# Scores of two attentions from rounded and rest parts of queries and keys

## The chip, the cores and the metric

The kernel runs on one core of a Trainium2 chip. The metric is the device time of one execution in microseconds (us), the median of several runs. The engines of the core are named as in the profile: PE is TensorE (the matmuls), PEld its weight loads, DVE is VectorE, ACT is ScalarE, POOL is GpSimd and SP is SyncE, which issues most transfers.

## What is computed

Two transformer blocks follow each other on one sequence of 256 tokens and 1024 channels. The first holds a gated feed-forward part, a stick-breaking attention with a second branch beside it, and another feed-forward part. The second block has two layers, each an attention and a squared-ReLU feed-forward part; these two attentions ("moba" and "fox" in the code, the second and third attention of the program) are what the change is about. With 256 tokens, moba has one block of keys, so both are causal softmax attentions over 16 heads of 64 channels, with a bias added to the scores:

```python
# moba, own block: distance penalty by head
s_own = (jnp.einsum('bhcd,bhkd->bhck', qc, k_own) * scale - slopes * dist_own)
s_own = jnp.where(dist_own >= 0, s_own, NEG_INF)
p_own = jax.nn.softmax(s_own, axis=-1)
# fox, blocks of 128 queries: forget gates, c is a running sum by head
sc = (jnp.einsum('bhqd,bhkd->bhqk', qb, k) * scale + cq[..., None] - c[:, :, None, :])
sc = jnp.where(kpos[None, :] <= tq[:, None], sc, NEG_INF)
p = jax.nn.softmax(sc, axis=-1)
return jnp.einsum('bhqk,bhkd->bhqd', p, v)
```

All inputs and outputs are float32.

## The kernel before, in words

Each engine runs a program of its own, written out by hand in order; semaphores tie them together, and nothing reorders them. Weights come in 448 units of up to 128x1024 through SP's queue into six buffers `raw`. ACT makes a rounded copy of each unit, `w_hi`, in the type fp32r (helper `hi`, L620), and DVE the rest, `w_lo` = raw - w_hi, also fp32r (helper `lo`, L972). Activations have such parts too (`xt_hi`, `xt_lo` and others). A projection then is three matmuls of fp32r operands, hi by hi, lo by hi and hi by lo, added in a bank of PSUM (helper `three`, L1454), in place of one matmul of fp32 operands.

Inside the attentions the small products are matmuls of plain fp32 operands. An attention works on 8 pairs of heads; the two heads of a pair lie in partitions 0 to 63 and 64 to 127. For each pair:

- PE projects queries and keys (`project`, 24 matmuls of 128x256 each) into two banks;
- DVE takes them out, times the rows' inverse roots, as `qt` (`q_evac`, L1105) and `kt` (`k_evac`, L1110), fp32, two buffers each;
- PE makes the scores (`scores`): for each head 128 queries by 128 keys (L1669) and 128 queries by 256 keys (L1671), four matmuls in all, the two heads in turn;
- DVE adds the bias and takes the row extremes (`first_part`, L1120, L1122), ACT takes the exponential (L719), DVE normalizes (L1140), PE transposes (`middle`, L1694), ACT copies the turned weights out (L745), and PE multiplies with the values (`weighted`, L1711, L1715).

A steady turn (`cycle(c, pr, e)`) has on PE: transposes of pair pr, weighted sum of pair pr-1, scores of pair pr+1, and the projection of pair pr+2. On DVE: `first_part`, `y_part`, `second_part`, `q_evac`, `lo(c+2)`, `k_evac`, `lo(c+3)`. On ACT: `second_part`, `y_part`, `first_part`, `hi(c+2)`, `hi(c+3)`. The first two pairs of an attention stand outside of this loop. The scores of pair 0 stand within the projection of the values, after its first unit (`first_scores`); those of pair 1 are in turn 0, with no weighted sum ahead of them. For moba, DVE stands there as `lo(b+8)`, `q_evac`, `k_evac`, `lo(b+9)`, `first_part(0)`; for fox the gates' cumulative sum lies between `q_evac` and `k_evac`, and `lo(b+9)` to `lo(b+11)` follow.

The stick-breaking attention uses the same functions; the change leaves its steps as they are.

Of the kernel before, what the change touches and what calls it, by code (L numbers as in the profile page):

```python
# [68 lines left out]
def att_sems(extra):  # L69
# [6 lines left out]
         "wm_done": HEADS}  # L76
SOFT = {"bias_done": HEADS, "sm_done": HEADS, "p_done": HEADS, "rs_done": HEADS, "pn_done": HEADS}

# [64 lines left out]
def two_blocks(nc, x_in, ff1_norm, ff1_w_gate, ff1_w_up, ff1_w_down, mix_norm, w_in, b_gate, gmlp_ln_g,  # L143
# [4 lines left out]
    with ctx:  # L148
# [57 lines left out]
        xq_hi = sb("xq_hi", [P, KT, S], F32R, scope=two)  # L206
        xq_lo = sb("xq_lo", [P, KT, S], F32R, scope=two)
        dist = sb("dist", [P, 3 * P], scope=two)
        nslope = sb("nslope", [P, HEADS], scope=two)
# [18 lines left out]
        def y_bank(phase, pr):  # L228
# [12 lines left out]
            "abs_done", "exp_done", "ln_done", "sp_done", "spm_done", "w_done", "wm_done",  # L241
            "y_ready", "y_hi", "y_lo", "bias_done", "sm_done", "p_done", "rs_done", "pn_done",
            "pj_done", "gelu_done", "gate_done", "bn_done", "bna_done", "lns_done", "lnr_done",
# [362 lines left out]
        def _(act):  # L606
# [94 lines left out]
            def attention(phase, soft, turn_b, stats):  # L701
# [11 lines left out]
                def first_part(pr, e):  # L713
# [13 lines left out]
                    if not soft:  # L727
# [4 lines left out]
                        for h in range(2):  # L732
                            act.wait_ge(s["exp_done"], own + 2 * pr + h + 1)
                            act.activation(work[0][:, h, 0:3 * P], work[0][:, h, 0:3 * P], ACT.Ln, bias=1.0)\
                                .then_inc(s["ln_done"], 1)

                def second_part(pr, e):
                    if pr:

                        act.wait_ge(s["y_ready"], at(phase, "y_ready") + pr)  # L740
                    for h in range(2):

                        act.wait_ge(s["r_ready"], hp + 2 * pr + h + 1)
                        src = t_bank[h] if soft else bank[4 + 2 * e + h]
                        act.activation(work[2][:, h, 0:3 * P], src[:, 0:3 * P], ACT.Copy if soft else ACT.Exp)\  # L745
                            .then_inc(s["w_done"], 1)
# [5 lines left out]
                def cycle(c, pr, e):  # L752

                    if soft:
                        second_part(pr, e)
                        if pr:
                            y_part(pr - 1)
                        first_part(pr + 1, 1 - e)
                        hi(c + 2)
                    else:  # L760
                        first_part(pr + 1, 1 - e)
                        second_part(pr, e)
                        hi(c + 2)
                        if pr:
                            y_part(pr - 1)
                    hi(c + 3)

                act.preload_act_table_set("natural_log_exp_and_others")
# [11 lines left out]
                if phase == "fox":  # L780
# [9 lines left out]
                    act.activation(fe, fe, ACT.Ln, bias=1.0).then_inc(s["fln_done"], 1)  # L790
                    for u in (8, 9, 10, 11):
                        hi(b + u)
                    first_part(0, 0)
                else:
# [5 lines left out]
                    row_of_roots()  # L800
                    hi(b + 9)
                    first_part(0, 0)
                    hi(b + 10)
                    hi(b + 11)
                values(1)
                for u in (12, 13):
                    hi(b + u)
                for pr in range(PAIRS - 2):
# [155 lines left out]
        def _(dve):  # L964
# [133 lines left out]
            def attention(phase, kind, turn_b, stats):  # L1098
# [9 lines left out]
                def k_evac(c, e, src=k_bank):  # L1108
                    consumed(dve, c + 1)
                    dve.tensor_tensor(kt[:, e, :], src[:, 0:S], rbc[:], ALU.mult).then_inc(s["kt_done"], 1)  # L1110

                def first_part(pr):
                    if kind == "stick":
# [34 lines left out]
                def cycle(c, pr, e):  # L1148

                    first_part(pr + 1)  # L1150
                    if kind != "stick" and pr:
                        y_part(pr - 1)
                    second_part(pr + 1)
                    q_evac(c, e)
                    lo(c + 2)
                    if kind == "stick" and pr:
                        y_part(pr - 1)
                    k_evac(c, e)
                    lo(c + 3)

# [8 lines left out]
                if kind == "fox":  # L1169
# [18 lines left out]
                    k_evac(b + 4, 0, bank[3])  # L1188
                    for u in (9, 10, 11):
                        lo(b + u)  # L1190
                else:
# [4 lines left out]
                    k_evac(b + 4, 0, bank[3])  # L1196
                    lo(b + 9)
                first_part(0)
                if kind != "fox":
# [7 lines left out]
                if kind == "fox":  # L1207
                    lo(b + 12)
                k_evac(b + 10, 1)
                lo(b + 13)  # L1210
                for pr in range(PAIRS - 2):
# [235 lines left out]
        def _(pe):  # L1447
# [176 lines left out]
            def attention(phase, kind, turn_phase, turn_b, fill):  # L1624
# [26 lines left out]

                def scores(pr, e):
                    pe.wait_ge(s["qt_done"], at(phase, "qt_done") + pr + 1)
                    pe.wait_ge(s["kt_done"], at(phase, "kt_done") + pr + 1)
# [4 lines left out]
                    if kind == "stick":  # L1659
# [3 lines left out]
                        for q, k, z in qk:  # L1663
                            pe.matmul(z[:, S:3 * P], k[:, P:S], q[:, P:S], start=False, stop=True,
                                      skip_group_check=True).then_inc(s["z_ready"], 1)
                        return

                    for q, k, z in qk:
                        pe.matmul(z[:, 0:P], q[:, 0:P], k[:, 0:P], start=True, stop=True)  # L1669
                    for h, (q, k, z) in enumerate(qk):  # L1670
                        ins = pe.matmul(z[:, P:3 * P], q[:, P:S], k[:, 0:S], start=False,  # L1671
                                        stop=True, skip_group_check=True)
                        ins.then_inc(s["z_ready"], 1)

# [285 lines left out]
```

## Time and profile before

| | |
|---|---|
| median of 3 runs | 1230.19 us (1230.16 to 1230.35) |
| the profiled execution, its own time | 1229.55 us |
| its span in the trace | 1227.8 us |
| granted TensorE clock, mean over the span | 0.999 |
| PE, DVE, ACT busy | 99%, 68%, 51% of the span |

The span runs from the first to the last instruction on the core; the time of the execution is 1.75 us more. Busy PE time is a union of instructions that overlap in a pipeline, so what one matmul costs in a stream is read from the distance of starts, not from its duration.

### The profile page before, as it was taken

To read this page: it belongs to the slowest core of one execution; us is meant where nothing else is said; L and a number is where in the kernel's file an instruction comes from. 1 tells how busy PE (TensorE), PEld (TensorE's weight loads), DVE (VectorE), ACT (ScalarE), POOL (GpSimd) and SP (SyncE) were. 2 spreads that over 40 slices of the span, in tenths; PEclk is the share of its full clock that TensorE was granted. 3 is DMA by queue.
4 is the path that set the end of the run, shared out by engine and by line. 5 is a ranking of instruction groups with operands and counts; after the bars stand their busy time and mean duration, and the time that the engine had idled before them with its cause. 6 is when DMAs were issued, how large, how long until landed. Compare 5 with 4: busy or idle time off the path is not lost.

```text
span 1227.8 us, 17592 instructions
## 1 busy us (share of the span) xinstructions
PE 1215.5 (99%) x6842; PEld 1036.1 (84%) x6842; DVE 836.0 (68%) x1277; ACT 628.1 (51%) x965; POOL 83.5 (7%) x180
## 2 busy tenths in 40 slices
PE   8999999999999999999999999999999999999998
PEld 7888888898888888888888988888888888888886
DVE  6977767454675568777776767865756676876754
ACT  5544446565553346444446656544446465744443
POOL 0000000121000001000003210000000540000000
PEclk9999999999999999999999999999999999999999
DMA  7756556543845455656655446866653655676640
GB/s 232 229 184 205 190 197 191 185 130 112 297 165 181 164 156 165 217 183 198 197 181 171 138 138 188 268 193 190 189 172 109 171 159 164 200 251 190 192 146 35
DMA packets 175195, 221.74 MB, mean 181 GB/s; under 512 B 9116, under 2 KB 103928, under 8 KB 175112
## 3 DMA queue, kind: packets, MB, share of 16 engines
q1 hardware_dynamic: 173784, 217.13, 56.2%
q0 software_dynamic: 880, 2.70, 0.8%
q8 instruction: 54, 0.88, 0.3%
q10 hardware_dynamic: 448, 0.79, 0.2%
q14 instruction: 29, 0.24, 0.1%
HBM read 219.52 MB, written 1.06 MB: 180 GB/s over the span
## 4 chain that ended last, share of the span: by engine, by line
PE 97%; DVE 1%; SPq 1%; ACT 1%; DMA 0%; issue 0%; ACTq 0%; DVEq 0%
PE bank L1454 56%; PE bank L1540 22%; PE bank L1547 11%; PE bank L1475 1%; PE bank L1711 1%; PE bank L1694 1%; PE bank L1671 1%; PE bank L1684 1%; PE bank L1669 1%; DVE w_lo L972 0%; PE bank L1715 0%; PE bank L1662 0%; SPq L306 0%; DMA raw<-in_ff_w_up 0%; PE bank L1688 0%; PE bank L1686 0%
## 5 line engine op out<-in xcount | busy, mean ns | idle before, releaser
L972 DVE TENSOR_TENSOR w_lo<-raw,w_hi 128x1024 fp32r<-128x1024 f32 (+1 forms) x448 | 491.6, 1120 | 200.3 <-ACT w_hi L620 199.6
L620 ACT ACTIVATE w_hi<-raw 128x1024 fp32r<-128x1024 f32 (+1 forms) x448 | 422.6, 972 | 273.3 <-PE bank L1547 138.9
L1540 PE MATMUL bank<-xt,w_hi 128*128 128x512 f32 x1216 | 321.7, 397 | 1.3 <-ACT w_hi L620 1.3
L1540 PEld LDWEIGHTS bank<-xt,w_hi 128*128 128x128 f32 x1216 | 214.9, 189 | 38.8 <-ACT w_hi L620 1.7
L1547 PEld LDWEIGHTS bank<-xt,w_lo 128*128 128x128 f32 x1216 | 168.1, 188 | 17.2
L1547 PE MATMUL bank<-xt,w_lo 128*128 128x256 f32 x1216 | 170.4, 278 | 0.0
L1454 PE MATMUL bank<-w_hi,xt 128*128 128x512 f32 x512 | 160.5, 395 | 0.0
L1454 PE MATMUL bank<-w_hi,yt_lo 128*128 128x512 f32 x336 | 132.4, 394 | 0.0
L1454 PE MATMUL bank<-w_lo,yt_hi 128*128 128x512 f32 x336 | 131.0, 390 | 0.0
L1454 PE MATMUL bank<-w_hi,yt_hi 128*128 128x512 f32 x336 | 130.9, 390 | 0.0
L1454 PEld LDWEIGHTS bank<-w_hi,xt 128*128 128x128 f32 x512 | 94.8, 188 | 22.0 <-issue 2.1
L1454 PE MATMUL bank<-xt,w_hi 128*128 128x256 f32 x640 | 110.4, 276 | 0.0
L1454 PE MATMUL bank<-w_lo,xt 128*128 128x512 f32 x256 | 100.2, 391 | 0.0
L1454 PEld LDWEIGHTS bank<-xt,w_hi 128*128 128x128 f32 x640 | 96.5, 188 | 0.2
L1026 DVE TENSOR_REDUCE work<-bank 128x256 f32<-128x512 f32 x152 | 96.1, 683 | 0.0
L1454 PE MATMUL bank<-xt,w_lo 128*128 128x256 f32 x320 | 89.9, 281 | 0.0
L1454 PE MATMUL bank<-w_hi,ht_lo 128*128 128x512 f32 x224 | 87.5, 390 | 0.0
L1454 PE MATMUL bank<-w_hi,ht_hi 128*128 128x512 f32 x224 | 87.2, 390 | 0.0
L1454 PE MATMUL bank<-w_lo,ht_hi 128*128 128x512 f32 x224 | 87.2, 389 | 0.0
L1454 PEld LDWEIGHTS bank<-w_hi,yt_lo 128*128 128x128 f32 x336 | 63.1, 188 | 13.8 <-issue 1.0
L1454 PEld LDWEIGHTS bank<-w_lo,yt_hi 128*128 128x128 f32 x336 | 63.1, 188 | 13.5
L1454 PEld LDWEIGHTS bank<-w_hi,yt_hi 128*128 128x128 f32 x336 | 63.1, 188 | 13.0
(196 smaller groups left out, 1142.6 us busy)
## 6 DMA issues: line engine op xcount, KB each, us to landing
raw<-in_w_up SPq DMA_DIRECT2D x64, 512.0 KB, 4.1
raw<-in_w_down SPq DMA_DIRECT2D x64, 512.0 KB, 4.5
raw<-in_w_in SPq DMA_DIRECT2D x56, 512.0 KB, 4.6
raw<-in_ff_w_gate SPq DMA_DIRECT2D x88, 256.0 KB, 3.6
raw<-in_ff_w_up SPq DMA_DIRECT2D x88, 256.0 KB, 4.4
raw<-in_ff_w_down SPq DMA_DIRECT2D x88, 256.0 KB, 4.7
raw<-in_moba_w_qkv SPq DMA_DIRECT2D x24, 512.0 KB, 4.3
raw<-in_w_o SPq DMA_DIRECT2D x16, 512.0 KB, 3.9
```

Of the source, the lines that this page charges most:

```text
L620: act.activation(w_hi[:, c % RING, 0:w], raw[:, c % RAW, 0:w], ACT.Copy).then_inc(s["hi_ready"], 1)
L972: dve.tensor_tensor(w_lo[:, c % RING, 0:w], raw[:, c % RAW, 0:w], w_hi[:, c % RING, 0:w].bitcast(F32), ALU.subtract).then_inc(s["lo_ready" ...
L1026: dve.tensor_reduce(work[0][:, q // 2, (q % 2) * S:(q % 2 + 1) * S], up_banks(m)[q][:].rearrange("p (a b) -> p b a", a=2), AX_X, ALU.add)\
L1454: ins = pe.matmul(dst, p, q, start=first and n == 0, stop=last and n == 2)
L1475: ins = pe.transpose(turn_place(phase, k)[:, tok * P:(tok + 1) * P], src[:, tok, k * P:(k + 1) * P], ident[:])
L1540: ins = pe.matmul(up_banks(m)[q][:], w_h[:, k % 2, q * P:(q + 1) * P], flat(xt[:, k, :, :]), start=k == 0, stop=False, skip_group_check=True)
L1547: ins = pe.matmul(up_banks(m)[q][:, 0:S], w_l[:, k % 2, q * P:(q + 1) * P], xt_hi[:, k, :], start=False, stop=k == KT - 1, skip_group_chec ...
L1669: pe.matmul(z[:, 0:P], q[:, 0:P], k[:, 0:P], start=True, stop=True)
L1671: ins = pe.matmul(z[:, P:3 * P], q[:, P:S], k[:, 0:S], start=False, stop=True, skip_group_check=True)
L1684: pe.matmul(z[:, 0:S], ntri[:], sp[:, h, 0:S], start=False, stop=True, skip_group_check=True)
L1694: ins = pe.transpose(t_bank[h][:, o * P:(o + 1) * P], work[1][:, h, o * P:(o + 1) * P], ident[:])
L1711: pe.matmul(y[rows, 0:S], vn[:, e, 0, rows], work[2][:, h, 0:S], start=True, stop=False)
```

## The change

In moba and fox, scores no longer come from fp32 matmuls of `qt` and `kt`. ACT copies each `qt` and `kt` of a pair into `qk_hi` (fp32r; index 0 queries, 1 keys; one buffer, not two), helper `rounded`. DVE writes the rest into `qk_lo`, helper `rest`. PE waits for both rests of the pair and makes, for each of the two shapes and each head, three matmuls: hi by hi, lo by hi and hi by lo. So a pair has 12 score matmuls of fp32r operands where it had 4 of fp32 operands.

```diff
+        qk_hi = sb("qk_hi", [P, 2, S], F32R, scope=two)
+        qk_lo = sb("qk_lo", [P, 2, S], F32R, scope=two)
...
+                def rounded(pr, n):
+                    if soft and pr < PAIRS:
+                        done = ("qt_done", "kt_done")[n]
+                        act.wait_ge(s[done], at(phase, done) + pr + 1)
+                        act.activation(qk_hi[:, n, :], (qt, kt)[n][:, pr % 2, :], ACT.Copy).then_inc(s["qk_hi"], 1)
...
                         first_part(pr + 1, 1 - e)
                         hi(c + 2)
+                        rounded(pr + 2, 0)
...
                     hi(c + 3)
+                    rounded(pr + 2, 1)
...
-                    for u in (8, 9, 10, 11):
-                        hi(b + u)
+                    rounded(0, 0)
+                    hi(b + 8)
+                    hi(b + 9)
+                    rounded(0, 1)
+                    hi(b + 10)
+                    hi(b + 11)
                     first_part(0, 0)
                 else:
...
                     hi(b + 9)
+                    rounded(0, 0)
+                    rounded(0, 1)
                     first_part(0, 0)
...
-                for u in (12, 13):
-                    hi(b + u)
+                hi(b + 12)
+                rounded(1, 0)
+                hi(b + 13)
+                rounded(1, 1)
...
+                def rest(pr, n):
+                    if kind != "stick":
+                        dve.wait_ge(s["qk_hi"], at(phase, "qk_hi") + 2 * pr + n + 1)
+                        dve.tensor_tensor(qk_lo[:, n, :], (qt, kt)[n][:, pr % 2, :], qk_hi[:, n, :].bitcast(F32),
+                                          ALU.subtract).then_inc(s["qk_lo"], 1)
...
                     q_evac(c, e)
                     lo(c + 2)
+                    rest(pr + 2, 0)
...
                     k_evac(c, e)
+                    rest(pr + 2, 1)
                     lo(c + 3)
...
                     k_evac(b + 4, 0, bank[3])
-                    for u in (9, 10, 11):
+                    rest(0, 0)
+                    lo(b + 9)
+                    rest(0, 1)
+                    for u in (10, 11):
                         lo(b + u)
                 else:
...
                     lo(b + 9)
+                    rest(0, 0)
+                    rest(0, 1)
                 first_part(0)
...
                 if kind == "fox":
                     lo(b + 12)
+                rest(1, 0)
                 k_evac(b + 10, 1)
+                rest(1, 1)
                 lo(b + 13)
...
                 def scores(pr, e):
+                    if kind != "stick":
+                        pe.wait_ge(s["qk_lo"], at(phase, "qk_lo") + 2 * pr + 2)
+                        q, k = ([v[:, n, :] for v in (qk_hi, qk_lo)] for n in range(2))
+                        for queries, keys in ((slice(0, P), slice(0, P)), (slice(P, S), slice(0, S))):
+                            zs = slice(0, P) if keys.stop == P else slice(P, 3 * P)
+                            for i, j in ((0, 0), (1, 0), (0, 1)):
+                                for h in range(2):
+                                    rows = slice(h * DH, (h + 1) * DH)
+                                    ins = pe.matmul(z_bank(e, h)[:, zs], q[i][rows, queries], k[j][rows, keys],
+                                                    start=keys.stop == P and i == j, stop=j == 1,
+                                                    skip_group_check=True)
+                                    if keys.stop == S and j == 1:
+                                        ins.then_inc(s["z_ready"], 1)
+                        return
...
-                    for q, k, z in qk:
-                        pe.matmul(z[:, 0:P], q[:, 0:P], k[:, 0:P], start=True, stop=True)
-                    for h, (q, k, z) in enumerate(qk):
-                        ins = pe.matmul(z[:, P:3 * P], q[:, P:S], k[:, 0:S], start=False,
-                                        stop=True, skip_group_check=True)
-                        ins.then_inc(s["z_ready"], 1)
```

PE in a steady turn of moba, from the weighted sum to the projection, before:

```order
L1711 MATMUL bank<-work,vn 64x256 [waits w_done,v_done]
L1711 MATMUL bank<-work,vn 64x256
L1715 MATMUL bank<-work,vn 64x128 x2
L1669 MATMUL bank<-kt,qt 128x128 [waits kt_done,qt_done]
L1669 MATMUL bank<-kt,qt 128x128
L1671 MATMUL bank<-kt,qt 128x256 x2
L1454 MATMUL bank<-xt,w_lo 128x256 [waits lo_ready]
```

The same place on PE now (line numbers of the changed code):

```order
L1753 MATMUL bank<-work,vn 64x256 [waits w_done,v_done]
L1753 MATMUL bank<-work,vn 64x256
L1757 MATMUL bank<-work,vn 64x128 x2
L1697 MATMUL bank<-qk_hi 128x128 [waits qk_lo]
L1697 MATMUL bank<-qk_hi 128x128
L1697 MATMUL bank<-qk_hi,qk_lo 128x128 x2
L1697 MATMUL bank<-qk_lo,qk_hi 128x128 x2
L1697 MATMUL bank<-qk_hi 128x256 x2
L1697 MATMUL bank<-qk_hi,qk_lo 128x256 x2
L1697 MATMUL bank<-qk_lo,qk_hi 128x256 x2
L1489 MATMUL bank<-xt,w_lo 128x256 [waits lo_ready]
```

The scores stand in the same place; the four matmuls are twelve, and they wait for the rests in place of `qt` and `kt`.

DVE at the first two pairs of moba, before (ISA rows are `first_part`; the rows of `first_part(0)` and `second_part(0)` between the two places are left to the code):

```order
L972 TENSOR_TENSOR w_lo<-raw,w_hi 128x1024 x3
L1105 SCALAR_TENSOR_TENSOR qt<-bank,rbc 128x256
L1110 TENSOR_TENSOR kt<-bank,rbc 128x256
L972 TENSOR_TENSOR w_lo<-raw,w_hi 128x1024
L1120 ISA work,mx<-bank,bias 128x128
...
L972 TENSOR_TENSOR w_lo<-raw,w_hi 128x1024 x2
L1105 SCALAR_TENSOR_TENSOR qt<-bank,rbc 128x256
L1110 TENSOR_TENSOR kt<-bank,rbc 128x256
L972 TENSOR_TENSOR w_lo<-raw,w_hi 128x1024
```

The same two places on DVE now:

```order
L991 TENSOR_TENSOR w_lo<-raw,w_hi 128x1024 x3
L1124 SCALAR_TENSOR_TENSOR qt<-bank,rbc 128x256
L1129 TENSOR_TENSOR kt<-bank,rbc 128x256
L991 TENSOR_TENSOR w_lo<-raw,w_hi 128x1024
L1135 TENSOR_TENSOR qk_lo<-qt,qk_hi 128x256
L1135 TENSOR_TENSOR qk_lo<-kt,qk_hi 128x256
L1146 ISA work,mx<-bank,bias 128x128
...
L991 TENSOR_TENSOR w_lo<-raw,w_hi 128x1024 x2
L1124 SCALAR_TENSOR_TENSOR qt<-bank,rbc 128x256
L1135 TENSOR_TENSOR qk_lo<-qt,qk_hi 128x256
L1129 TENSOR_TENSOR kt<-bank,rbc 128x256
L1135 TENSOR_TENSOR qk_lo<-kt,qk_hi 128x256
L991 TENSOR_TENSOR w_lo<-raw,w_hi 128x1024
```

In pair 0 both subtractions stand behind the weight rest that follows `kt`; in pair 1 one stands on each side of the operation that writes `kt`.

## Rows read from the trace of the kernel before

**Rows 1.** The page: busy time, and the chain that ended last.

```profile
PE 1215.5 (99%) x6842; PEld 1036.1 (84%) x6842; DVE 836.0 (68%) x1277; ACT 628.1 (51%) x965; POOL 83.5 (7%) x180
...
PE 97%; DVE 1%; SPq 1%; ACT 1%; DMA 0%; issue 0%; ACTq 0%; DVEq 0%
```

**Rows 2.** Timeline, steady score group of moba, PE: start, duration (us), line, count.

```profile
684.27 0.49 PE L1669 MATMUL bank<-kt,qt 64*128 64x128 f32 x4
684.59 0.60 PE L1671 MATMUL bank<-kt,qt 64*128 64x256 f32 x4
685.12 0.38 PE L1454 MATMUL bank<-xt,w_lo 128*128 128x256 f32 x1
```

**Rows 3.** Timeline, the weight loads of the same stretch.

```profile
684.26 0.30 PEld L1669 LDWEIGHTS bank<-kt,qt 64*128 64x128 f32 x4 [0.17 <-issue]
684.48 0.31 PEld L1671 LDWEIGHTS bank<-kt,qt 64*128 64x128 f32 x4
685.12 0.19 PEld L1454 LDWEIGHTS bank<-xt,w_lo 128*128 128x128 f32 x1 [0.33 <-issue]
685.23 0.31 PEld L1454 LDWEIGHTS bank<-xt,w_hi 128*128 128x128 f32 x2
```

**Rows 4.** Timeline, PE, matmuls of 16 columns in fox.

```profile
950.34 0.37 PE L1756 MATMUL bank<-logf,ones 128*128 128x16 f32 x2
950.57 0.37 PE L1757 MATMUL bank<-logf,tri 128*128 128x16 f32 x2
```

**Rows 5.** Timeline, PE, a stream of rounded products of 256 columns, three in turn.

```profile
677.96 0.28 PE L1454 MATMUL bank<-xt,w_lo 128*128 128x256 f32 x1
...
678.30 0.28 PE L1454 MATMUL bank<-xt,w_lo 128*128 128x256 f32 x1
```

**Rows 6.** Groups by form, ACT: rounded copies; busy us, mean ns of one.

```profile
L620 ACT ACTIVATE w_hi<-raw 128x1024 fp32r<-128x1024 f32 x360 | 370.8, 1058 | 256.7 <-PE bank L1547 127.7 <-PE bank L1454 62.6 <-PE bank L1540 46.0
L620 ACT ACTIVATE w_hi<-raw 128x512 fp32r<-128x512 f32 x88 | 52.2, 620 | 16.5 <-PE bank L1547 11.2 <-PE bank L1540 4.3
```

**Rows 7.** Timeline, all engines, steady pair of moba, from its keys to its scores.

```profile
690.87 0.42 DVE L1110 TENSOR_TENSOR kt<-bank,rbc 128x256 f32<-128x256 f32 x1 [0.85 <-PE bank L1454]
...
692.22 0.49 PE L1669 MATMUL bank<-kt,qt 64*128 64x128 f32 x4
```

**Rows 8.** Timeline, all engines, first pair of moba.

```profile
660.16 0.41 DVE L1110 TENSOR_TENSOR kt<-bank,rbc 128x256 f32<-128x256 f32 x1
...
660.50 1.22 DVE L972 TENSOR_TENSOR w_lo<-raw,w_hi 128x1024 fp32r<-128x1024 f32 x1
...
660.84 0.49 PE L1669 MATMUL bank<-kt,qt 64*128 64x128 f32 x4
...
662.36 0.08 DVE L1122 DVE_READ_ACCUMULATOR2_ANT mx<- 128x1 f32 x1
...
662.47 0.40 ACT L719 ACTIVATE work<-work,mx 128x128 f32<-128x128 f32 x1 [2.59 <-DVE mx L1122]
```

**Rows 9.** Timeline, all engines, second pair of moba.

```profile
675.72 0.42 DVE L1110 TENSOR_TENSOR kt<-bank,rbc 128x256 f32<-128x256 f32 x1 [1.35 <-PE bank L1454]
...
676.29 0.49 PE L1669 MATMUL bank<-kt,qt 64*128 64x128 f32 x4
```

**Rows 10.** Timeline, all engines, second pair of fox; in brackets the idle time ahead.

```profile
970.12 0.41 DVE L1110 TENSOR_TENSOR kt<-bank,rbc 128x256 f32<-128x256 f32 x1
...
970.65 0.33 PEld L1669 LDWEIGHTS bank<-kt,qt 64*128 64x128 f32 x4 [1.66 <-issue]
970.68 0.49 PE L1669 MATMUL bank<-kt,qt 64*128 64x128 f32 x4 [1.45 <-DVE kt L1110]
```

**Rows 11.** Timeline, all engines, first pair of fox.

```profile
951.42 0.40 DVE L1110 TENSOR_TENSOR kt<-bank,rbc 128x256 f32<-128x256 f32 x1
...
951.75 2.34 DVE L972 TENSOR_TENSOR w_lo<-raw,w_hi 128x1024 fp32r<-128x1024 f32 x2
...
953.73 0.49 PE L1669 MATMUL bank<-kt,qt 64*128 64x128 f32 x4
```

More of the change, by code:

```diff
@@ L76 @@
          "wm_done": HEADS}
-SOFT = {"bias_done": HEADS, "sm_done": HEADS, "p_done": HEADS, "rs_done": HEADS, "pn_done": HEADS}
+SOFT = {"qk_hi": HEADS, "qk_lo": HEADS, "bias_done": HEADS, "sm_done": HEADS, "p_done": HEADS, "rs_done": HEADS, "pn_done": HEADS}
 PHASES = [
@@ L241, in two_blocks @@
             "abs_done", "exp_done", "ln_done", "sp_done", "spm_done", "w_done", "wm_done",
-            "y_ready", "y_hi", "y_lo", "bias_done", "sm_done", "p_done", "rs_done", "pn_done",
+            "y_ready", "y_hi", "y_lo", "qk_hi", "qk_lo", "bias_done", "sm_done", "p_done", "rs_done", "pn_done",
             "pj_done", "gelu_done", "gate_done", "bn_done", "bna_done", "lns_done", "lnr_done",
@@ L1665, in scores @@
                                       skip_group_check=True).then_inc(s["z_ready"], 1)
-                        return
-                    for q, k, z in qk:
-                        pe.matmul(z[:, 0:P], q[:, 0:P], k[:, 0:P], start=True, stop=True)
-                    for h, (q, k, z) in enumerate(qk):
-                        ins = pe.matmul(z[:, P:3 * P], q[:, P:S], k[:, 0:S], start=False,
-                                        stop=True, skip_group_check=True)
-                        ins.then_inc(s["z_ready"], 1)
                 def middle(pr, e):
```

## The prediction

> **What bounds the kernel now.** I read the page's busy times and its chain that ended last first: TensorE (PE) is busy 99% of the span and holds 97% of the chain [rows 1]. So PE work counts at its full length, and a PE wait is added to the end. VectorE (DVE) and ScalarE (ACT) have room, and their work counts only where PE waits for it. Next I read one score group of a steady pair in order of time [rows 2]: it begins at 684.27 and the projection behind it at 685.12, so a group takes 0.85 us. There are 16 (8 pairs, two attentions). Each code line issues two fp32 matmuls and shows four records, so an fp32 matmul goes through in two passes. The loads of these records [rows 3] show what paces them. Four loads of the first line lie between 684.26 and 684.48, two heads side by side, so one pair of loads takes 0.11 us. Last I read what stands between the last written keys and the scores in four places [rows 7 to 10]; there the slack differs much.
>
> **The products on PE.** The 0.85 us are: the first load 0.11, two narrow passes of 128 columns 0.11 each, two wide ones of 256 columns 0.21 to 0.22 each (the wide line's 0.60 us hold 0.22 between its passes and 0.38 of the last record), and the rest, 0.09, before the full-height load of the projection. Afterwards there are three narrow and three wide products of rounded operands per head. A rounded product of 256 columns takes 0.34/3 = 0.113 us [rows 5]. A narrow one has less to stream, but its load binds: matmuls of only 16 columns still come 0.11 us apart (0.23 for two) [rows 4], and rounded loads come 0.11 apart too (685.12 to 685.23) [rows 3]. If the heads still lie side by side, the group becomes 0.11 + 3 x 0.11 + 3 x 0.113 + 0.09 = 0.87 us. That is 0.01 to 0.02 more than now; 16 groups: 0.2 us. The arithmetic that is saved (four cycles a column against three) is paid back to the loads. The bounds: if columns alone set the narrow products, 0.057 each, the group falls by 0.16; at the other end stand the rivals below. I take the load, the row it is nearest to.
>
> A row shows 0.11 us for a matmul however few its columns [rows 4]. The Trainium skill ("TensorE: Matmul & The Clock Gate", Back-to-back issue gap) gives about 81 ns per matmul of 128 columns in a stream of loads and matmuls. By that the sum below would be 16 x 3 x 0.03 = 1.4 us smaller; the rows do not bear it out.
>
> **The added chain.** Where PE waited for the written keys (kt), it now waits for: kt, a copy by ACT into qk_hi, a subtraction by DVE into qk_lo. No row has that ACT copy at 256 columns; between 0.620 us at 512 and 1.058 at 1024 columns [rows 6] the line falls to 0.620 - 0.219 = 0.40. The subtraction I take at 0.42, as the other 256-column operations of DVE [rows 7]. Handing over from DVE to ACT took 0.03 (662.36 + 0.08 to 662.47) [rows 8]; I take 0.04 for both crossings. From DVE to a waiting PE it took 0.12 to 0.15 (970.12 + 0.41 to 970.65 and 970.68) [rows 10]; I take 0.13. So scores can start 0.04 + 0.40 + 0.04 + 0.42 + 0.13 = 1.03 us after kt is written, if both engines are free.
>
> - Steady pairs 2 to 7, twelve in both attentions: kt is written at 690.87 + 0.42 = 691.29 and scores start at 692.22, after PE has done the transposes and the weighted sums [rows 7]. These cover 0.93 of 1.03 us; 0.10 is left. 12 x 0.10 = 1.2 us. If ACT or a crossing is off by 0.1 in all, this is 0 to 2.4. The half for the queries is hidden: it follows qt, which DVE writes ahead of kt with a weight rest between them.
> - First pair of the second attention: DVE subtracts only behind the weight rest that stands after kt and ends at 660.50 + 1.22 = 661.72 [rows 8]; two subtractions at the pace of 0.34 that qt, kt and the rest show (660.16 to 660.50) end at 662.40, and PE starts at 662.53, where it started at 660.84: 1.69 us. Of this, 1.2 is the weight rest in the way. ACT's two copies end by 660.57 + 0.04 + 2 x 0.40 = 661.41 and do not matter.
> - Its second pair: kt is written at 676.14 and scores start at 676.29 with only transposes between [rows 9]. 676.14 + 1.03 = 677.17: 0.88 us.
> - Second pair of the third attention: here PE waits for kt already, 1.45 us [rows 10]. Now the query subtraction goes ahead of kt on DVE (0.34 at its pace), and the chain behind it: 970.53 + 0.34 + 1.03 = 971.90 against 970.68: 1.22 us.
> - Its first pair: PE has more to do before scores. kt is written from 951.42 on, and weight rests of some 1.2 us follow [rows 11]. With one subtraction ahead of the first of these and one behind it, the second ends near 953.63; PE starts at 953.76 instead of 953.73: 0.03 us.
>
> Queued behind the new waits: on DVE the weight rest after kt, which ends about 0.9 us later than before, while PE needs it only for the key projection, 24 products of 0.113 us [rows 5] after the end of the scores; on ACT the copy of the transposed weights, which waits for PE's weighted sum anyway in steady pairs. Both are covered. The 64 new operations (32 x 0.40 on ACT, 32 x 0.42 on DVE) otherwise lie in idle time. No DMA is added.
>
> **The sum.** 1.69 + 0.88 + 1.22 + 0.03 + 1.2 = 5.0 us of PE waits, and 0.2 us of PE work: 5.2 us. The profiled execution took 1229.55 us, so 1234.8; the median of the runs is 0.64 above it, at 1230.19, so 1235.4.
>
> **Rivals.** (1) *Narrow rounded products stream at the old price.* No rounded product under 256 columns stands in the trace. If 128 columns cost four cycles a column as fp32 does, each takes 0.22 (what 256 columns at two cycles take [rows 2]) instead of 0.11: 16 x 3 x 0.11 = 5.3 us more, 1240.7. Against it: rounded products run at one cycle at 256 columns [rows 5], and each is one record.
> (2) *Rounded products of the two heads do not run side by side.* Then six more slots of 0.112 a group: 16 x 0.67 = 10.8 us, 1246.2. Against it: the halves of the array are used as before, with the same banks, and [rows 2, 3] show pairs.
> (3) *Loads of rounded operands don't bind, and the time does not rise measurably.* If such a load took about a quarter of 0.11 us, narrow products would take 0.057 and the first load 0.03: a group falls by 0.16 + 0.08, sixteen by 3.8 us, and the time is 1231.6, within 0.2%. It decides from 0.17 us a group on, since (5.2 - 2.5)/16 = 0.17. Against it: two rounded loads in a row are 0.11 apart [rows 3]. [...]
> (4) *The chain is hidden or longer than I think.* If the ACT copy and the crossings are 0.1 shorter, the twelve steady waits vanish and with shorter first pairs some 3 us remain, 1233; nothing in this removes the waits of the first two pairs.
>
> **How the numbers follow.** The forecast holds with 0.66, at 1233.7 to 1237.2 by its own terms; rival 1 has 0.15, rival 2 0.05, rival 3 0.05, rival 4 with what I have not thought of 0.09. The likeliest gives 1235.4. From 1232.0 to 1241.8 lie the forecast, rival 1 and half of rival 4, some 0.8. Under 0.2% (2.5 us) a measurement of this kernel cannot tell a change from none. Faster by more: 0.03. Within: 0.09 (rival 3 and a part of rival 4). Slower: 0.88.
>
> **What would show it.** In the changed profile the list of PE's waits should name DVE's qk_lo, 15 times or so, some 6.5 us with the 1.45 that is there now: about 2.7, 1.7 and 0.9 us in three places, and some 0.1 in each of twelve. A score group should last 0.87 us from its first load to the projection's: 0.71 would show rival 3's columns, 1.2 rival 1, 1.5 rival 2. The forecast is wrong if the steady wait is absent or the narrow products are not paced at 0.11 us.

## The result and the profile after

The changed kernel takes 1234.82 us (median of 6 runs, 1232.99 to 1236.55), the kernel before, on the same chip, 1230.18 us (1229.28 to 1230.40): ratio 1.0036, 95% interval 1.0025 to 1.0047. So it is slower by 4.6 us, more than the 0.2% that can be told from no change. Forecast were 1235.4 us and +5.2. Two executions among the experiments below, one of `products_only` (1732.31 us at a mean granted clock of 0.656) and the only one of `before_again` (the kernel before, 2463.07 us, its matmuls twice as far apart throughout), are left out of every number in this document.

The profiled execution of the changed kernel took 1233.56 us, 4.0 more than the profiled one of before. Its page, the lines that answer to [rows 1]:

```profile
PE 1217.4 (99%) x6906; PEld 1041.3 (85%) x6906; DVE 846.8 (69%) x1309; ACT 640.9 (52%) x997; POOL 92.8 (8%) x180
...
PE 94%; DVE 2%; ACT 2%; DMA 1%; SPq 1%; issue 0%; POOL 0%; POOLq 0%; ACTq 0%; DVEq 0%
```

PE is busy 1.9 us longer, with 64 more matmul records. Its share of the chain that ended last falls from 97 to 94%; DVE and ACT, 1% each before, now hold 2% each: the chain now leaves PE for the copies and subtractions in more places. The list of PE's waits (engine, line, releaser; us in total, times, longest):

```profile
PE bank L1697 <- DVE qk_lo L1135: 3.7, 3, 1.5
```

L1697 is the line of the scores, L1135 the subtraction. The list shows three waits, 3.7 us in all, and not the fifteen and 6.5 us forecast: the twelve steady ones are too short to be listed. A steady pair of the second attention, timeline, all engines (start, duration in us, engine, line, operation, count, in brackets the idle time ahead and what ended it), against [rows 2, 7]:

```profile
693.17 0.42 DVE L1129 TENSOR_TENSOR kt<-bank,rbc 128x256 f32<-128x256 f32 x1 [0.53 <-PE bank L1489]
...
693.63 0.42 ACT L744 ACTIVATE qk_hi<-kt 128x256 fp32r<-128x256 f32 x1 [1.05 <-DVE kt L1129]
...
694.08 0.43 DVE L1135 TENSOR_TENSOR qk_lo<-kt,qk_hi 128x256 fp32r<-128x256 f32 x1 [0.48 <-ACT qk_hi L744]
...
694.56 0.33 PE L1697 MATMUL bank<-qk_hi 64*128 64x128 f32 x2
...
694.73 0.28 PE L1697 MATMUL bank<-qk_hi,qk_lo 64*128 64x128 f32 x2
...
694.84 0.28 PE L1697 MATMUL bank<-qk_lo,qk_hi 64*128 64x128 f32 x2
...
694.95 0.33 PE L1697 MATMUL bank<-qk_hi 64*128 64x256 f32 x2
...
695.12 0.28 PE L1697 MATMUL bank<-qk_hi,qk_lo 64*128 64x256 f32 x2
...
695.24 0.28 PE L1697 MATMUL bank<-qk_lo,qk_hi 64*128 64x256 f32 x2
...
695.44 0.38 PE L1489 MATMUL bank<-xt,w_lo 128*128 128x256 f32 x1
```

From the start of the scaled keys to the scores it is now 1.39 us, before 1.35: the wait is 0.04. The group lasts 695.44 - 694.56 = 0.88 us, before 0.855. Two heads still run side by side (x2 in each line), and narrow products follow at 0.11 (694.73, 694.84, 694.95). The first two pairs of the second attention, against [rows 8] and [rows 9]:

```profile
660.06 1.22 DVE L991 TENSOR_TENSOR w_lo<-raw,w_hi 128x1024 fp32r<-128x1024 f32 x1
...
661.19 0.42 DVE L1135 TENSOR_TENSOR qk_lo<-qt,qk_hi 128x256 fp32r<-128x256 f32 x1
...
661.52 0.42 DVE L1135 TENSOR_TENSOR qk_lo<-kt,qk_hi 128x256 fp32r<-128x256 f32 x1
...
662.00 0.33 PE L1697 MATMUL bank<-qk_hi 64*128 64x128 f32 x2 [1.53 <-DVE qk_lo L1135]
...
677.10 0.42 DVE L1129 TENSOR_TENSOR kt<-bank,rbc 128x256 f32<-128x256 f32 x1 [0.64 <-PE bank L1489]
...
678.48 0.33 PE L1697 MATMUL bank<-qk_hi 64*128 64x128 f32 x2 [0.77 <-DVE qk_lo L1135]
```

The weight rest stands ahead of both subtractions, as forecast, and PE stands idle for 1.53 and 0.77 us where it had no wait. The second pair of the third attention, against [rows 10]:

```profile
971.43 0.61 DVE L1135 TENSOR_TENSOR qk_lo<-qt,qk_hi 128x256 fp32r<-128x256 f32 x1
...
971.97 0.41 DVE L1129 TENSOR_TENSOR kt<-bank,rbc 128x256 f32<-128x256 f32 x1
...
972.41 0.42 ACT L744 ACTIVATE qk_hi<-kt 128x256 fp32r<-128x256 f32 x1 [0.96 <-DVE kt L1129]
...
972.86 0.66 DVE L1135 TENSOR_TENSOR qk_lo<-kt,qk_hi 128x256 fp32r<-128x256 f32 x1 [0.48 <-ACT qk_hi L744]
...
973.58 0.33 PE L1697 MATMUL bank<-qk_hi 64*128 64x128 f32 x2 [1.40 <-DVE qk_lo L1135]
```

Here the chain is longest (keys to scores 1.61 us against 0.56 before), and yet PE waits 1.40 us, no longer than the 1.45 of before. That was the open question.

Where did the 4.0 us go? I matched every matmul that is not a score with its fellow of before and read where the distance between the two grows. In the program's first 20 us it falls by 0.55 (0.16 of it is a shorter wait of PE for the input; the rest was not traced to a cause). Then: first pair 1.60, second pair 0.82, twelve steady waits 12 x 0.04 = 0.48, sixteen groups 16 x 0.028 = 0.45, pair 0 of the third attention 0.04, its pair 1 -0.05, elsewhere 0.15. That leaves 1.0, and it lies in five whole stretches of projections that run slower: three products take 0.353 us in the changed kernel, 0.34 before [rows 5]. Timeline of the changed kernel, PE:

```profile
676.19 0.28 PE L1489 MATMUL bank<-xt,w_lo 128*128 128x256 f32 x1
...
676.54 0.28 PE L1489 MATMUL bank<-xt,w_lo 128*128 128x256 f32 x1
```

### The profile page after: what moved, and what is told of

Read it like the earlier page. It is cut to its first block, busy times and chain, and to the rows that moved or that the text cites. A ratio compares the mean times of both kernels' runs of the same rounds, so it can differ in the third digit from the quotient of the medians.

```text
span 1231.8 us, 17769 instructions
## 1 busy us (share of the span) xinstructions
PE 1217.4 (99%) x6906; PEld 1041.3 (85%) x6906; DVE 846.8 (69%) x1309; ACT 640.9 (52%) x997; POOL 92.8 (8%) x180
## 4 chain that ended last, share of the span: by engine, by line
PE 94%; DVE 2%; ACT 2%; DMA 1%; SPq 1%; issue 0%; POOL 0%; POOLq 0%; ACTq 0%; DVEq 0%
PE bank L1489 54%; PE bank L1575 22%; PE bank L1582 11%; PE bank L1753 1%; PE bank L1697 1%; PE bank L1510 1%; PE bank L1736 1%; PE bank L1726 1%; DVE w_lo L991 1%; DMA c_all<-c_dram 0%; PE bank L1757 0%; PE bank L1712 0%; SPq L308 0%; DMA raw<-in_ff_w_up 0%; ACT work L644 0%
```

## The experiments

The edits are shown shortened, some steps in words. Two theories. **Chain**: PE waits for the copy and the subtraction, so the time lies at the three first pairs, and covering or shortening the chain gives it back. **Products**: the twelve rounded products in the place of four fp32 matmuls cost the time. This table is worked out from the traces, one execution of each kernel. A gap is the time from the start of the last matmul ahead of the scores to the start of the first score; a group is the time from there to the next matmul behind the scores. Slow stretches are those of the sixteen (seventeen where one is cut in two) in both attentions with 118 ns a product.

```
                2nd att., gap    3rd att.  steady  steady  slow
                pair 0  pair 1   pair 1    gap     group   stretches
before           0.33    0.23     1.72     0.20    0.856    0
before_look      0.33    0.23     1.35     0.20    0.856    0
after            1.93    1.04     1.68     0.24    0.884    5
after_again      1.93    1.04     2.28     0.24    0.882    2
chain_only       1.93    1.04     2.20     0.24    0.856    4
products_only    0.33    0.23     1.10     0.20    0.882    2
rest_first       1.04    1.04     2.11     0.24    0.882    1
wide_narrow      1.93    1.04     1.37     0.24    0.908    0
split            1.68    0.58     0.58     0.20    0.884    1
cover            0.33    0.21     0.58     0.24    0.885    2
fox_order        1.93    1.04     1.24     0.24    0.885    4
mixed, best      0.33    0.21-0.23 0.91/0.21 0.20  0.776    0/1
```

**The change taken apart.** `chain_only` puts the old scores behind the new chain; `products_only` keeps the number and shape of the products and drops the chain (it leaves out the rests, so its scores are not those of the reference).

```diff
 chain_only: scores
     pe.wait_ge(s["qk_lo"], at(phase, "qk_lo") + 2 * pr + 2)
-    twelve products of qk_hi, qk_lo
+    pe.matmul(z[:, 0:P], q[:, 0:P], k[:, 0:P], ...)          # per head, q, k = qt, kt
+    pe.matmul(z[:, P:3 * P], q[:, P:S], k[:, 0:S], ...)
 products_only: DVE and PE
-    rounded(pr, n) on ACT, rest(pr, n) on DVE
+    DVE scales q and k into qk_hi[:, e, n, :] (fp32r) itself
+    pe.wait_ge(s["kt_done"], ...);  q, k = ([qk_hi[:, e, n, :]] * 2 for n in range(2))
```

> The copies on ACT, the subtractions on DVE and PE's wait for qk_lo stay; the scores themselves are again the four fp32 matmuls of qt and kt. Theory (the waits are the cost): +2.9 us against before, 1233.1, and up to 1.0 more if the slow cadence of the projections comes with it. Rival (the twelve products are the cost): within 0.5 us of before, 1230.2 to 1230.7.

> The twelve rounded products stay, but all of them read one rounded tile that DVE's scaling writes directly (the parts of rest are left out, so the scores come three times too large); no copy on ACT, no subtraction, PE waits for DVE's scaling as before. Theory: sixteen groups at +0.03 us, +0.45 us, 1230.6, and up to 1.0 more if the slow cadence goes with the products. Rival (the products are the cost): +4 to +5 us, 1234.5.

Measured: `chain_only` 1236.02 us, ratio 1.0048 (1.0033 to 1.0063); `products_only` 1230.43, ratio 1.0004 (0.9994 to 1.0014). The products alone are worth 0.5 us, about what sixteen groups at +0.03 give, and the interval does not tell that from nothing; the chain alone makes the kernel as slow as the whole change does. The theory of the products falls. But `chain_only` is 2.9 us above the 1233.1 that I gave the chain, 1.9 above it with the slow stretches. In its profiled execution 1.67 us more than before have passed when the second attention begins, where the change does nothing; at that place the other profiled executions lie between 0.44 us ahead of the first trace of before and 1.53 us behind it, so that much of a single execution is not the change. The next run shows another part.

**The changed kernel once more.**

> The changed kernel once more. Theory (exposed chain of copy and subtraction): +4 to +5 us against the kernel before, of it about 2.9 us in PE's waits for qk_lo (1.6 and 0.8 at the first two pairs of the second attention, 0.04 at each steady pair), 0.45 us in the sixteen groups of score matmuls, and the rest, about 1.0 us in the first profile, in whole stretches of projections that run at 117.8 ns a product instead of 113.3. Rival: if that last 1.0 us belongs to the change itself, the same stretches run slow again; if it is a chance of the single execution, others do, or none.

Measured: 1235.04 us, ratio 1.0038 (1.0023 to 1.0053). The gaps of the second attention repeat to 0.01 us. The slow stretches do so in part: two in place of five, and both are among the five. `chain_only` has four without a rounded score, at other places, and the two profiled executions of the kernel before have none. One place stands out: the projection of the second attention's pair 1 is slow in six of the eight profiled executions with twelve products and in none of the five without. So neither chance nor the products account for all of them; what starts one stays open. The third attention's pair 1 differs, and with it the clock. First the scores of `after_again` there, then stretches of `after_again` (the busy times of the engines, then PEclk, the granted clock, DMA share, GB/s), then the same stretch of the changed kernel's first profile:

```profile
974.49 0.33 PE L1697 MATMUL bank<-qk_hi 64*128 64x128 f32 x2 [2.00 <-DVE qk_lo L1135]
```

```profile
973.00:976.00 3.00, 1.51 (x16) 1.38 (x17) 2.52 (x6) 1.18 (x3) 2.77 (x6) 0.97 0.83 221
976.00:980.00 4.00, 4.00 (x24) 4.00 (x23) 2.21 (x12) 2.81 (x9) 2.03 (x5) 0.59 0.66 192
980.00:990.00 10.00, 10.00 (x93) 9.34 (x93) 8.43 (x23) 6.84 (x17) 4.91 (x10) 1.00 0.40 114
```

```profile
976.00:980.00 4.00, 4.00 (x37) 4.00 (x37) 3.24 (x9) 3.54 (x9) 1.15 (x3) 1.00 0.64 190
```

PE waited 2.00 us, and behind the wait the granted clock stands at 0.59 for 4 us: most of that stretch runs at 1.2 GHz, 24 matmuls go through where 37 did, and 4 x 0.41 = 1.6 us are lost on top of the wait. `chain_only`, with a gap of 2.20 us there, shows the same (0.57); the executions with gaps up to 2.11 us there show 1.00. So a wait of 2.0 us there cost 3.6. Of the changed kernel's first six executions, the three with a mean granted clock of 0.998 took 1235.20 to 1236.55 us and the three with 0.999 or 1.000 took 1232.99 to 1234.44. That fits a fall in half of them but does not show it: the profiled execution of `mixed` below has 0.998 without one.

**The weight rest in the way.**

```diff
 DVE, second attention, pair 0
-    lo(b + 9)
     rest(0, 0)
     rest(0, 1)
+    lo(b + 9)
```

> The changed kernel, but in the second attention DVE takes the weight rest of unit b+9 behind the two subtractions of pair 0, not ahead of them. Theory: of the 1.6 us that PE waits at that pair's scores about 1.2 go, so 1.2 us less than the changed kernel (about 1233.6 where the changed kernel is 1234.8). Rival (the wait there is set by the copies on ACT, not by the rest on DVE): no difference.

Measured: 1232.89 us, ratio 1.0024 (1.0013 to 1.0034). The gap falls from 1.93 to 1.04, by 0.89 and not 1.2. Timeline of `rest_first`, DVE and PE:

```profile
662.14 0.43 DVE L1135 TENSOR_TENSOR qk_lo<-qt,qk_hi 128x256 fp32r<-128x256 f32 x1 [0.15 <-ACT qk_hi L744]
662.48 0.42 DVE L1135 TENSOR_TENSOR qk_lo<-kt,qk_hi 128x256 fp32r<-128x256 f32 x1
...
662.96 0.33 PE L1700 MATMUL bank<-qk_hi 64*128 64x128 f32 x2 [0.64 <-DVE qk_lo L1135]
```

With the rest out of the way DVE now waits 0.15 us for ACT, and the two copies are next in line. The median fell by more than the gap (2.1 us against `after_again`). The profiled executions differ by 1.54 us: the gap gives 0.89, the third attention's pair 1 with the fall of the clock, which `rest_first` does not show, 1.78, one slow stretch fewer 0.2, and `rest_first` loses 1.33 ahead of the second attention.

**Two waits in place of one.** PE runs the products that need no rest of the keys first.

```diff
 scores
-    pe.wait_ge(s["qk_lo"], at(phase, "qk_lo") + 2 * pr + 2)
+    pe.wait_ge(s["qk_hi"], at(phase, "qk_hi") + 2 * pr + 2)
+    pe.wait_ge(s["qk_lo"], at(phase, "qk_lo") + 2 * pr + 1)
     for i, j in ((0, 0), (1, 0), (0, 1)):
+        if j:
+            pe.wait_ge(s["qk_lo"], at(phase, "qk_lo") + 2 * pr + 2)
         narrow and wide products of q[i], k[j], both heads
```

> The changed kernel, but PE's scores wait in two steps: the four pairs of products that need no rest of the keys run first (narrow and wide hi x hi and lo x hi), and only the last two pairs (hi x lo) wait for the second subtraction. Theory (the chain kt, copy 0.42, subtraction 0.43 is what PE waits for, in series): the subtraction and its handoff, 0.46 us, go behind 0.55 us of products; 0.45 less at each of the three first pairs and 0.04 at each of twelve steady ones, 1.8 less than the changed kernel, 1233.0 to 1233.2. Rival (PE waits for something else of DVE's queue, such as the weight rests): under 0.5 less.

Measured: 1232.31 us, ratio 1.0018 (1.0008 to 1.0027), 0.7 us better than expected. The steady gap is back at 0.20, pair 1 of the second attention falls by 0.46: the subtraction was in series, and hiding it is worth its length. Pair 0 falls by 0.25 only, since there the first subtraction already stands behind the weight rest. The third attention's pair 1 falls by more than the subtraction, to 0.58; the bias rows came earlier in this execution (below).

**What paces a narrow product.**

```diff
 scores
-    pe.matmul(z_bank(e, h)[:, zs], q[i][rows, queries], k[j][rows, keys], ...)
+    pe.matmul(z_bank(e, h)[:, zs.start:zs.start + S], q[i][rows, queries], k[j][rows, 0:S], ...)
```

> The changed kernel, but the 96 narrow products take 256 moving columns in place of 128 (they overlap the wide ones, so the scores are not those of the reference). Theory (a narrow product is paced by its weight load at about 0.11 us, and 256 rounded columns take 0.113 to 0.118 us): 0.005 us a pair of products, a group from 0.885 to at most 0.91 us. Rival (a narrow product is paced by its 128 columns and something else adds the rest): 0.05 us more for each of three pairs, a group at 1.04 us.

Measured: 1233.96 us in one run; a steady group is 0.908 us, 0.024 more than the changed kernel's. Twice the columns cost 0.008 us a pair of products, where columns alone would have cost 0.05. The timeline of `wide_narrow`, PE, shows the pairs of a group 0.11 to 0.12 us apart, narrow or wide (three of the six):

```profile
695.44 0.28 PE L1697 MATMUL bank<-qk_hi,qk_lo 64*128 64x256 f32 x2
695.55 0.28 PE L1697 MATMUL bank<-qk_lo,qk_hi 64*128 64x256 f32 x2
695.67 0.29 PE L1697 MATMUL bank<-qk_hi 64*128 64x256 f32 x2
```

So with rounded products a narrow score costs nearly what a wide one costs. The next run uses that.

**Each width in its own kind.**

```diff
 scores
+    wait qt_done, kt_done
+    narrow 128 x 128 scores: one fp32 product per head from qt, kt
     wait qk_lo
     wide scores: three rounded products per head
```

> The narrow 128 x 128 scores in fp32 from qt and kt, as in the kernel before, and only the wide ones in three rounded products; PE waits for kt ahead of the narrow and for qk_lo ahead of the wide ones. Theory (narrow rounded products lose, wide ones gain; 0.22 us of narrow fp32 work covers part of the chain): a group at 0.77 to 0.79 us, so 1.6 us less in sixteen groups than the changed kernel, 0.5 less in the steady waits and 0.6 less at the three first pairs: 2.7 less, 1232.1 to 1232.3. Rival (a change between fp32 and rounded products inside a group costs some 0.1 us): 1.6 us worse than that, about 1233.8.

Measured: 1230.84 us, ratio 1.0002 (0.9993 to 1.0012), 1.4 us better than expected. Timeline of `mixed`, PE, a steady group:

```profile
695.03 0.49 PE L1694 MATMUL bank<-kt,qt 64*128 64x128 f32 x4
695.28 0.37 PE L1700 MATMUL bank<-qk_hi 64*128 64x256 f32 x2
695.48 0.28 PE L1700 MATMUL bank<-qk_hi,qk_lo 64*128 64x256 f32 x2
695.60 0.28 PE L1700 MATMUL bank<-qk_lo,qk_hi 64*128 64x256 f32 x2
695.81 0.38 PE L1489 MATMUL bank<-xt,w_lo 128*128 128x256 f32 x1
```

0.78 us from the first score to the projection, 0.08 less than before; changing kinds inside a group costs nothing to be seen. The profiled execution has no slow stretch and no fall of the clock, which the changed kernel's times, from which I had reckoned, hold in part; that this makes the median better is a reading. At the first pairs the wait now stands inside the group (1.37, 0.59 and 0.82 us in three).

**The chain covered.** The second attention's scores of pair 0 stand one unit later, and half a query projection stands ahead of pair 1 in both.

```diff
-rows_times(b + 6, 0, bank[6:8], xkv, hooks={1: first_scores})
+rows_times(b + 6, 0, bank[6:8], xkv, hooks={2 if phase == "moba" else 1: first_scores})
 cycle on PE, pr == 0
+    pe.wait_ge(s["qt_done"], at(phase, "qt_done") + 2)
+    project(c, 0, 0)
     scores(1, 1)
-    project_pair(c)
+    project(c, 0, 1); project(c, 1, 0); project(c, 1, 1)
```

> The changed kernel with its chain covered at the first pairs: the second attention's scores of pair 0 stand one unit of 2.7 us later in PE's order, and in both attentions half of the next query projection (1.36 us) stands ahead of the scores of pair 1. Theory: PE's waits for qk_lo fall from 3.7 to 4.3 us to under 0.6, about 3.8 us less than the changed kernel, 1231.0 to 1231.2, and 1 us more is saved in executions where TensorE's clock falls at the third attention's pair 1. Rival (what is late next is the softmax of pair 1, so that PE waits at its transposes instead): 1 us or more of the 3.8 comes back as a wait for DVE's work.

Measured: 1232.39 us, ratio 1.0014 (1.0004 to 1.0023), 1.2 us above what was expected. The gaps of the second attention's two first pairs are gone, the third attention's pair 1 has 0.58 left, and the rival came too, at another place than it named: pair 2 of each attention now has a gap of 1.18 where 0.20 stood. Timeline of `cover`:

```profile
682.86 0.39 PE L1489 MATMUL bank<-xt,w_hi 128*128 128x256 f32 x2
...
684.03 0.42 DVE L1129 TENSOR_TENSOR kt<-bank,rbc 128x256 f32<-128x256 f32 x1
...
685.62 0.33 PE L1697 MATMUL bank<-qk_hi 64*128 64x128 f32 x2 [0.91 <-DVE qk_lo L1135]
```

PE's projection of the keys ends near 683.1, but DVE takes them up only at 684.03: the softmax of pair 1, begun later, a weight rest and the subtraction of the queries stand ahead.

**All of it together.** `best` is `mixed` and `cover` with the last rounded product waiting by itself, a quarter in place of half a projection in the second attention, and on DVE the scaling of the keys ahead of the subtraction of the queries.

```diff
 DVE cycle
     lo(c + 2)
-    rest(pr + 2, 0)
     k_evac(c, e)
+    rest(pr + 2, 0)
     rest(pr + 2, 1)
 PE cycle, pr == 0
-    project(c, 0, 0)
+    project(c, 0, 0, ks=range(4) if kind == "fox" else range(2))
```

> Narrow scores in fp32, wide ones in three rounded products of which the last waits by itself for the rest of the keys; the second attention's scores of pair 0 one unit later; ahead of the scores of pair 1 a quarter (second attention) or half (third) of the next query projection; the scaling of the keys ahead of the subtraction of the queries on DVE. Theory: no wait for qk_lo over 0.3 us is left, a steady group at 0.78 us saves 0.08 us each against the kernel before, 1.1 us in fourteen, and the wait of 1.4 us that the kernel before has at the third attention's pair 1 is covered: 2.5 us faster than before, 1227.7 to 1228.2. Rival (DVE's softmax of pair 1 is late next, as in cover, and hands the wait to the scores of pair 2): 1 us in each attention comes back, 1229.7 to 1230.2.

Measured: 1228.08 us, ratio to before 0.9985 (0.9976 to 0.9994): faster than before by 1.7 us, inside the expected range and clear of 1 in its interval, though less than the 0.2% named above, and by 6.7 us faster than the change in the medians. No line on qk_lo stands among PE's waits any more (a short wait is left that the list leaves out: the group of the third attention's pair 2 lasts 1.02 us, not 0.78):

```profile
PE bank L1913 <- POOL ident L484: 1.7, 1, 1.7
PE bank L1575 <- ACT w_hi L622: 1.3, 1, 1.3
PE bank L1510 <- DMA x<-in_x: 1.2, 1, 1.2
PE bank L1545 <- DVE work L1090: 0.7, 1, 0.7
PE bank L1489 <- DVE w_lo L991: 0.2, 1, 0.2
```

**Why the third attention's pair 1 cost less than forecast.** PE's wait there hangs on the bias: POOL needs the rows of c, which travel through DRAM, DVE's softmax of pair 0 needs the bias, and DVE comes to pair 1 only behind it. These are the rows of the changed kernel and of `before_look`: DVE's copy of ct, which starts that journey, and POOL's first bias row.

```profile
953.67 0.41 DVE L1213 COPY ct<-bank 16x256 f32<-16x256 f32 x1 [0.85 <-PE bank L1799]
...
962.79 0.40 POOL L518 TENSOR_TENSOR bias<-cn,c_all 128x128 f32<-128x128 f32 x1 [4.77 <-DMA c_all<-c_dram]
```

```profile
950.92 0.41 DVE L1185 COPY ct<-bank 16x256 f32<-16x256 f32 x1 [2.28 <-PE bank L1757]
...
961.04 0.40 POOL L516 TENSOR_TENSOR bias<-cn,c_all 128x128 f32<-128x128 f32 x1 [5.79 <-DMA c_all<-c_dram]
```

From ct to the bias it is 9.1 us in the changed kernel, 10.1 in `before_look`; 10.5 in the first trace of before, 10.1 in `products_only`, and 8.3 to 9.5 in the nine executions with the change's order of copies. So the bias comes about 1 us earlier in those executions, and DVE, which waits for it, reaches the keys earlier: that pays for most of the longer chain. Two runs asked whether the order does it (`before_again`, the long execution, was meant to ask first).

```diff
 fox_order: third attention, ACT and DVE
-    rounded(0, 0); hi(b + 8); hi(b + 9); rounded(0, 1); hi(b + 10); hi(b + 11)
+    hi(b + 8); hi(b + 9); hi(b + 10); hi(b + 11); rounded(0, 0); rounded(0, 1)
-    rest(0, 0); lo(b + 9); rest(0, 1); lo(b + 10); lo(b + 11)
+    lo(b + 9); lo(b + 10); lo(b + 11); rest(0, 0); rest(0, 1)
```

> The changed kernel, but in the third attention's beginning ACT rounds the weights b+8 to b+11 first, as in the kernel before, and DVE takes the weight rests b+9 to b+11 first; the copies and subtractions of pair 0 stand behind them. In the traces so far the first bias row is computed 10.5 us (before) and 10.1 us (products_only) behind the copy of ct where the weights come in the old order, and 8.7 to 9.5 us in six executions with the change's order. Theory (the change's order of the weight copies frees the raw buffers later, so weight transfers are issued later and the c rows land earlier): 10.0 to 10.5 us again. Rival (the interval is chance, or follows from the pair's chain itself): 8.7 to 9.5 us. PE then waits about 2.5 us at that attention's pair 0, which puts the time near 1236 whichever holds.

> The kernel before in another execution, for the interval from the copy of ct to the first bias row in the third attention, and for the cadence of the projections. In its first trace the interval is 10.5 us and none of sixteen stretches of 256-column products in the two attentions runs at 118 ns; with the change's order of weight copies the interval was 8.7 to 9.5 us. Theory (the order sets the interval, apart from a few tenths): 10.0 to 10.6 us again. Rival (chance sets it): anything from 8.6 to 10.6. For the slow cadence, theory (chance, in any kernel): one or more stretches of the sixteen; rival (it belongs to the rounded scores): none.

Measured: `before_look` 1229.13 us, 10.1 us and no slow stretch, where the theory of chance had expected one or more; `fox_order` 1239.68 us and 9.8 us. The interval of the kernel before is thus no chance of one trace, though PE's gap at pair 1 is 1.35 in `before_look` and was 1.72. 9.8 lies outside both ranges, above every execution with the change's order and below every one with the old: it speaks for the order, by a quarter of a microsecond, and I leave the cause open. `fox_order` took 3.7 us more than I gave it, and it shows the clock once more: PE waits 2.24 us at pair 0, and the granted clock is 0.52 in the 7 us behind it, 7 x 0.48 = 3.4 us lost (stretches as above):

```profile
960.00:967.00 7.00, 6.68 (x24) 5.42 (x25) 0.19 (x2) 0.00 (x0) 1.77 (x5) 0.52 0.80 225
```

## Why the prediction was right, term by term

- **First pair of the second attention**: 1.69 forecast, 1.60 measured. The reason held (the weight rest ends ahead of both subtractions), but of the 1.2 us given to the rest only 0.89 came back when it was moved; the copies were next.
- **Its second pair**: 0.88 forecast, 0.82 measured.
- **Steady pairs**: 12 x 0.10 forecast, 12 x 0.04 measured. The mis-sized piece is the last handoff: I took 0.13 us from DVE to a waiting PE from [rows 10]; here the scores start 0.05 us after the subtraction ends (694.08 + 0.43 to 694.56). ACT's copy took 0.417 against the 0.40 that the line through two sizes gave, and the whole chain 0.97 us (693.17 + 0.42 to 694.56) against 1.03. So rival 4, a shorter chain, came in part, and the sign that the forecast named, a list of some fifteen waits, did not show; the steady wait is there, at 0.04.
- **Second pair of the third attention**: 1.22 forecast. The chain grew by 1.05 us (0.56 to 1.61), but the gap ahead of the scores by -0.05 in the changed kernel's first profile and by 0.55 in `after_again`; over five executions with that chain (1.37 to 2.28) the mean is 0.4 above that of two of before (1.92 against 1.54). The step that failed is that kt would come when it came before: what decides when DVE reaches it is the landing of the c rows, and that moved too; why it moved stays open.
- **Score groups**: 16 x 0.015 forecast, 16 x 0.028 measured (`products_only`: 0.5 us in all). Rival 1 (four cycles a column) would have made 1.2 us of a group, rival 2 1.5, rival 3 0.71; 0.88 excludes them, and `wide_narrow` shows why rival 3 fails: the products come 0.11 us apart with 128 columns and with 256. The Trainium skill ("TensorE: Matmul & The Clock Gate", Weight-path perf modes) has a faster weight load for 128 weights of a type other than FP32, in theory fourfold for fp8; on rounded operands the loads come 0.11 us apart and none at a quarter of that, so these runs show no sign of it, nor of the 81 ns for 128 columns (same page, Back-to-back issue gap).
- **What no term held**: whole stretches of projections at 118 ns in place of 113 (0.2 us each, none to five in an execution), and the fall of the clock behind the third attention's pair 1 (1.6 to 1.7 us, in two profiled executions of the five with the change's wait at that place).

The terms that were too large (0.7 in the steady pairs, 0.8 to 1.3 in the third attention) and those that were missing are of one size, so the total, +4.6 against +5.2, is closer than its parts deserve: that much is luck. The sign and the mechanism are shown: the chain alone brings the loss, the products alone do not, and letting products go ahead of the second subtraction (`split`) or other matmuls ahead of the scores (`cover`) gives back about half of it each.

## What to carry to other kernels

A product split into rounded parts puts two engines in series between the operand and the matmul; on a kernel whose matmul engine is busy nearly all the time (99% here), look for the places where nothing stands between operand and use (first pairs, not the steady loop), and either move other matmuls there or let the products that need no rest go first. Split only what is wide enough to gain: a rounded product of 128 columns cost what one of 256 did here, 0.11 us. And price the clock: a wait of 2.0 us of the matmul engine was followed here by a loss of 1.6 us at half clock.

## What the runs showed of the hardware that was not expected

- Rounded products of 256 columns have two paces, 113 and 118 ns, and a stretch of 48 keeps the one with which it begins (three products 0.34 or 0.353 us). The slow one occurs with and without rounded scores; its cause is open.
- The granted clock fell to 1.2 GHz right behind waits with gaps of 2.2 to 2.6 us (mean 0.57 to 0.59 over 4 us, 0.52 over 7 us), and stayed at full behind gaps up to 2.11 us in the two attentions.
- DVE's 256-column subtraction took 0.61 and 0.66 us in the third attention while POOL was at work (971.43, 972.86), 0.40 to 0.43 elsewhere. One at 676.03 that also lay beside POOL's work took 0.43, so POOL as the cause is not shown.
